# Running the first two units of a retention layer chunk by chunk in six PSUM banks

## What was changed

- Units 0 and 1 of both retention layers run chunk by chunk: unit 0 chunk 0, unit 1 chunk 0, unit 0 chunk 1 and so on (`second_unit`, `ps_val`). Their six results go to banks 2, 4, 6, 3, 5 and 1 (`PAIR_BANK`). ScalarE empties them in the order of `key_evac`, with the split of unit 2's weights between them, and the first five transposes of the first head go to the banks just emptied (`tok_bank`).
- In layer 0, unit 1's weights are loaded after the second chunk of x and split during chunk 0; in both retention layers unit 2's weights are loaded earlier.
- In the attention, TensorE's wait for the state update of the block before (`r_su`) moves behind the three matmuls on `sdh` and `sdl`.
- Rows 0 to 2 of x are reloaded as soon as the last head's blocks 2, 4 and 6 are done, ahead of the first output weights; two rows share a semaphore.

```diff
         tab_ld, page_cp = sem("tab_ld"), sem("page_cp")
-        x_saved, x_back = sem("x_saved"), sems("x_back", KT)
+        x_saved, x_back = sem("x_saved"), sems("x_back", 3)
...
+        PAIRED = (UNIT_AT[0], UNIT_AT[3])
+        PAIR_BANK = {(0, 0): 2, (0, 1): 4, (0, 2): 6, (1, 0): 3, (1, 1): 5, (1, 2): 1}
...
+            for first in PAIRED:
+                if first <= u < first + 2:
+                    return first * NC_ + (2 * c + (u - first) + 1 + CR_PS)
...
             act.wait_ge(w_loaded[j % 2], raw.half(j) * 16 + 16)
-            act.wait_ge(unit_ps, ps_val(unit.at(j), 2) - 2 * NC_ if q is None else out_ps(unit, q))
+            act.wait_ge(unit_ps, ps_val(unit.at(j) - 2, 2) if q is None else out_ps(unit, q))
...
+        def pair_bank(u, j, c):
+            return bank[PAIR_BANK[j, c]] if j < 2 and u - j in PAIRED else unit_bank(j, c)
...
                     pe.wait_ge(w_lo, w_val(unit, j, 0))
-                pe.wait_ge(unit_ev, (ev_val(unit.at(j), c) if q is None else out_ev(unit, q)) - 2)
-            out = (unit_bank(j, c) if q is None else bank[q % 2])[:, 0:w]
+                if q is None and j < 2 and unit.at(0) in PAIRED:
+                    if (j, c) == (1, 2):
+                        pe.wait_ge(unit_ev, unit.at(0) * NC_ + CR)
+                else:
+                    pe.wait_ge(unit_ev, (ev_val(unit.at(j), c) if q is None else out_ev(unit, q)) - 2)
+            out = (pair_bank(unit.at(j), j, c) if q is None else bank[q % 2])[:, 0:w]
...
             if back is not None and c == 0 and j < AWAY_ROWS:
-                dve.wait_ge(x_back[j], back)
+                dve.wait_ge(x_back[j // 2], back)
...
                     sp.dma_start(ident[:, :], A["c_ident"]).then_inc(const_ld, 16)
+                if c == 1:
+                    load_w(sp, Pos(0), 1, w_block(A["ret_w_in"][0], 0, KT, RQK + P))
...
                 unit_chunk(pe, Pos(0), 0, c, 0, ks=range(6, KT), new_h=True)
+                second_unit(pe, 0, c)
...
                     fill_high(act, 0, c, range(k, k + 1))
-                if c == 1:
+                if c == 0:
...
                 for j in range(2, 10):
-                    weights(h, (j,))
+                    if h or j > 2:
+                        weights(h, (j,))
...
                 sp.wait_ge(tab_ld, 16)
-            weights(0, (0, 1) if lay else (1,))
+            weights(0, (0, 1, 2) if lay else (2,))
...
             head(RH - 1)
+            for k in range(3):
+                sp.wait_ge(r_st, done(8 * RH * (j_ + 1) - 8 + 2 * k + 2))
+                x_reload(sp, lay, k)
...
                             stage_load(sp, st, f, k0, j)
-                        if lay in (0, 3):
-                            x_reload(sp, lay, j)
...
                 for j in range(2 if x == 0 else 0, KT):
-                    if lay in (0, 3) and x == 0 and j < AWAY_ROWS:
-                        x_reload(sp, lay, j)
+                    if lay in (0, 3) and x == 0 and j + 1 < AWAY_ROWS:
+                        x_reload(sp, lay, j + 1)
...
             src = A["x_cols"][k * P:(k + 1) * P, :] if lay == 0 else x_d[k:k + 1, :, :].rearrange("a p t -> (a p) t")
-            sp.dma_start(xT[:, k, :], src).then_inc(x_back[k], 16)
+            sp.dma_start(xT[:, k, :], src).then_inc(x_back[k // 2], 16)
...
                     norm_pe(pe, lay + 1, 2)
-                    first_unit(pe, lay + 1, 1)
-                    first_unit(pe, lay + 1, 2)
+                    if UNIT_AT[lay + 1] in PAIRED:
+                        second_unit(pe, lay + 1, 0)
+                    for c in (1, 2):
+                        first_unit(pe, lay + 1, c)
+                        if UNIT_AT[lay + 1] in PAIRED:
+                            second_unit(pe, lay + 1, c)
...
+        def second_unit(pe, lay, c):
+            unit_chunk(pe, Pos(UNIT_AT[lay]), 1, c, FILL_AT[lay])
...
                 for q, (j, c) in enumerate(out_order(more or final)):
-                    residual_dve(dve, unit, q, j, c, final, sqb, sqn, 16 * (lay // 3 + 1) if lay in (0, 3) and x == 0 else None)
+                    residual_dve(dve, unit, q, j, c, final, sqb, sqn, 32 * (lay // 3 + 1) if lay in (0, 3) and x == 0 else None)
...
+        def tok_bank(first, s):
...
+            js, cs = divmod(s - 1, NC_)
+            return bank[PAIR_BANK[js, cs]] if first and s <= 5 else TR
...
                     j, c = divmod(s, NC_)
-                    if not (first and j == 0):
+                    if not (first and j < 2):
...
                         pe.wait_ge(unit_ev, ev_val(unit.at(js), cs))
-                        pe.wait_ge(r_te, prior(ntr.at(s - 1)))
+                        if not (first and 2 <= s <= 5):
+                            pe.wait_ge(r_te, prior(ntr.at(s - 1)))
+                        out = tok_bank(first, s)
...
                             src = kT[:, js, b * P:b * P + w] if js < 2 else kvc[:, (s - 1) % 2, b * P - c0:b * P - c0 + w]
-                            last = nc.tensor.transpose(TR[0:w, b * P - c0:b * P - c0 + P], src, ident[:, :])
+                            last = nc.tensor.transpose(out[0:w, b * P - c0:b * P - c0 + P], src, ident[:, :])
...
                         pe.wait_ge(r_on, prior(n8.at(r)))
-                        pe.wait_ge(r_su, prior(n8.at(r)))
...
                         last = nc.tensor.matmul(OB[:, :], sdl[:, r % 2, :], vth[:, r, :], start=False, stop=(r == 0))
+                        pe.wait_ge(r_su, prior(n8.at(r)))
...
+                def key_evac(j, c):
+                    c0, w = CHUNKS[c]
+                    act.wait_ge(unit_ps, ps_val(unit.at(j), c))
+                    act.activation(kT[:, j, c0:c0 + w], pair_bank(unit.at(j), j, c)[:, 0:w], ACT.Copy,
+                                   scale=RDK ** -0.5).then_inc(unit_ev, 1)
...
                     c0, w = CHUNKS[c]
-                    if c == 0 and not (first and j == 0):
+                    if c == 0 and not (first and j < 2):
...
                     src = unit_bank(j, c)[:, 0:w]
-                    act.wait_ge(unit_ps, ps_val(unit.at(j), c))
+                    if j >= 2:
+                        act.wait_ge(unit_ps, ps_val(unit.at(j), c))
...
                             act.wait_ge(r_fo, prior(n1.at(0)))
-                        act.activation(kT[:, j, c0:c0 + w], src, ACT.Copy, scale=RDK ** -0.5).then_inc(unit_ev, 1)
+                        if not first:
+                            key_evac(j, c)
+                        elif s == 0:
+                            key_evac(0, 0)
+                            key_evac(0, 1)
+                            split_hi(act, unit, raw, 2)
+                            key_evac(0, 2)
+                            for x in range(NC_):
+                                key_evac(1, x)
...
                         act.wait_ge(r_tr, done(ntr.at(s - 1)))
-                        tok = TR[:, 0:nb * P].rearrange("p (b n) -> p b n", b=nb)
+                        tok = tok_bank(first, s)[:, 0:nb * P].rearrange("p (b n) -> p b n", b=nb)
...
                         dve.wait_ge(r_hi, done(n18.at(s - 1)))
-                        src = TR[:, 0:nb * P].rearrange("p (b n) -> p b n", b=nb)
+                        src = tok_bank(h == 0, s)[:, 0:nb * P].rearrange("p (b n) -> p b n", b=nb)
...
```

## What the kernel has to compute

```python
def retention_chunk(S0, qkv, lg):
    ...
    s = jnp.einsum('bihd,bjhd->bhij', q, k) * decay
    o = jnp.einsum('bhij,bjhv->bihv', s, v)
    ...
    o = o + jnp.einsum('bihd,bhdv->bihv', q, S0) * q_dec[None, :, :, None]
    ...
    S = jnp.exp(C * lg)[None, :, None, None] * S0 + jnp.einsum('bjhd,bjhv->bhdv', k * k_dec[None, :, :, None], v)
    return S, o

def retention_branch(h, S0, w_in, w_out):
    B, T, _ = h.shape
    q, k, v, g = jnp.split(h @ w_in, [RET_QK, 2 * RET_QK, 2 * RET_QK + RET_V], axis=-1)
    ...
    S, o = lax.scan(lambda S, c: retention_chunk(S, c, lg), S0.astype(jnp.float32),
                    (to_chunks(q), to_chunks(k), to_chunks(v)))
    o = jnp.moveaxis(o, 0, 1).reshape(B, T, RET_HEADS, RET_DV)
    o = rms_norm(o).reshape(B, T, RET_V).astype(h.dtype)
    return (o * jax.nn.silu(g)) @ w_out, S

def reference(...):
    ...
    for i in range(DEPTH):
        kind, j = i % N_MIXERS, i // N_MIXERS
        hp = rms_norm(xp, norm_g[i])
        hs = rms_norm(xs, norm_g[i])
        if kind == 0:
            S0 = jnp.zeros((Bp, RET_HEADS, RET_DK, RET_DV), jnp.float32)
            op, Sp = retention_branch(hp, S0, ret_w_in[j], ret_w_out[j])
            os_, Ss = retention_branch(hs, state_ret[j], ret_w_in[j], ret_w_out[j])
        ...
        xp = xp + op.astype(xp.dtype)
        xs = xs + os_.astype(xs.dtype)
```

## Baseline

| | |
|---|---|
| time before | 3273.43 us, median of 3 runs (3272.81 to 3280.8) |
| the profiled execution | 3276.99 us, its span 3275.2 us |
| PE busy | 3120.3 us (95% of the span) |
| PEld busy | 2838.0 us (87%) |
| DVE busy | 1372.2 us (42%) |
| ACT busy | 1267.7 us (39%) |
| POOL busy | 561.9 us (17%) |
| granted TensorE clock, mean | 0.986 |

### Profiler output for the unedited kernel

How to read it: one execution, slowest core, us unless ns; L and a number is a source line. 1 busy time by engine, 2 the same in 40 slices (tenths; PEclk the granted TensorE clock), 3 DMA queues, 4 the chain that set the end, 5 groups by cost and what they waited for, 6 DMA issues and landing times.

```text
span 3275.2 us, 51546 instructions
## 1 busy us (share of the span) xinstructions
PE 3120.3 (95%) x19978; PEld 2838.0 (87%) x19978; DVE 1372.2 (42%) x3480; ACT 1267.7 (39%) x2709; POOL 561.9 (17%) x432
## 2 busy tenths in 40 slices
PE   6999999998998999999979899989799999999899
PEld 4989898997997888888859899979798989899799
DVE  3241514226344444444445777763524151422631
ACT  4332423334234555455543455532433332333321
POOL 1112021111211111011101223222111211111121
PEclk8999999999999999999999999999999999999999
DMA  5848586776413444444453122232234242425742
GB/s 164 256 151 248 168 245 194 213 240 224 145 56 116 139 136 155 142 147 143 141 187 100 34 64 63 64 106 82 63 125 129 88 148 89 151 78 163 240 138 80
DMA packets 531892, 459.78 MB, mean 140 GB/s; under 512 B 25091, under 2 KB 464387, under 8 KB 531651
## 3 DMA queue, kind: packets, MB, share of 16 engines
q1 hardware_dynamic: 425570, 334.75, 32.8%
q10 hardware_dynamic: 106080, 121.74, 10.8%
HBM read 354.39 MB, written 169.14 MB: 160 GB/s over the span
## 4 chain that ended last, share of the span: by engine, by line
PE 79%; DVE 10%; issue 4%; ACT 4%; DMA 2%; ACTq 1%; SPq 1%; POOL 0%; DVEq 0%
PE psum L301 20%; PE psum L302 20%; PE psum L303 20%; PE psum L959 3%; PE psum L1419 2%; DVE Hl L341 2%; PE psum L1392 2%; DVE hraw L385 2%; PE psum L936 1%; DVE hraw L435 1%; PE psum L1408 1%; PE psum L1931 1%; PE psum L1462 1%; PE psum L976 1%; PE psum L1431 1%
## 5 line engine op out<-in xcount | busy, mean ns | idle before, releaser
L301 PE MATMUL psum<-Hh,Wh 128*128 128x384 f32 (+1 forms) x4896 | 1633.6, 334 | 92.9 <-DVE Hl L341 31.6
L302 PE MATMUL psum<-Hl,Wh 128*128 128x384 f32 (+1 forms) x4896 | 1574.7, 322 | 0.0
L303 PE MATMUL psum<-Hh,Wl 128*128 128x384 f32 (+1 forms) x4896 | 1574.0, 321 | 0.0
L301 PEld LDWEIGHTS psum<-Hh,Wh 128*128 128x128 f32 x4896 | 931.5, 190 | 147.7 <-issue 55.0
L257 POOL TENSOR_TENSOR Wl<-wraw,Wh 128x512 fp32r<-128x512 f32 (+1 forms) x416 | 533.3, 1303 | 2518.3 <-ACT Wh L248 2517.2
L302 PEld LDWEIGHTS psum<-Hl,Wh 128*128 128x128 f32 x4896 | 932.3, 190 | 6.2 <-issue 0.3
L303 PEld LDWEIGHTS psum<-Hh,Wl 128*128 128x128 f32 x4896 | 930.2, 190 | 0.0
L248 ACT ACTIVATE Wh<-wraw 128x512 fp32r<-128x512 f32 (+1 forms) x416 | 235.1, 615 | 267.3 <-PE psum L303 148.2
L445 DVE TENSOR_TENSOR xT<-psum,xT 128x384 f32<-128x384 f32 x168 | 86.3, 514 | 294.8 <-PE psum L303 294.1
L334 ACT ACTIVATE Hh<-hraw 128x384 fp32r<-128x384 f32 (+1 forms) x252 | 116.5, 489 | 153.8 <-DVE hraw L435 82.4
L1020 ACT ACTIVATE hraw<-psum 128x384 f32<-128x384 f32 (+1 forms) x96 | 44.0, 458 | 279.3 <-PE psum L303 279.3
(11 more groups left out here) (212 smaller groups left out, 3164.7 us busy)
## 6 DMA issues: line engine op xcount, KB each, us to landing
wraw<-in_ret_w_in SPq DMA_DIRECT2D x96, 512.0 KB, 4.4
scratch_kc<-in_cache_kt SPq DMA_DIRECT2D x64, 512.0 KB, 6.4
scratch_vc<-in_cache_vt SPq DMA_DIRECT2D x64, 512.0 KB, 6.7
arena<-in_state_ret ACTq DMA_DIRECT2D x64, 512.0 KB, 6.9
out_ret_state_sample<-arena ACTq DMA_DIRECT2D x64, 512.0 KB, 5.1
arena<-scratch_kc SPq DMA_DIRECT2D x64, 512.0 KB, 4.3
arena<-scratch_vc SPq DMA_DIRECT2D x64, 512.0 KB, 4.5
scratch_on<-arena ACTq DMA_DIRECT2D x78, 256.0 KB, 2.4
```

The source lines that it names most:

```text
L301: nc.tensor.matmul(out, hi, xh, start=(k == 0), stop=False)
L302: nc.tensor.matmul(out, hi, xl, start=False, stop=False)
L303: last = nc.tensor.matmul(out, lo, xh, start=False, stop=(k == kt - 1))
```

## Expected

TensorE is busy for 95% of the span, so time is won only where it idles. Savings of 14, 11, 9 and 2 us sum to 36 us: 3273 - 36 = 3237 us; predicted 3238 us, range 3227 to 3256 us.

## Timing with the edit

Run time went down by 1.5%.

The kernel with the change takes 3224.38 us (median of 4 runs, 3220.96 to 3228.7) against 3274.26 us before, measured beside it (4 runs): a ratio of 0.9845, 95% interval 0.9833 to 0.9857, so 49.9 us less. The forecast was 3238 us with a range from 3227 to 3256 us.

What follows compares the result with a forecast made beforehand.

Steps and rivals of the forecast that it cites:

- the starts: Start of layers 0 and 3: unit 1 runs in TensorE's gaps and no bank must come free, saving 14 and 11 us.
- the state wait: TensorE waits 13.2 us in 24 places for VectorE's state update; three matmuls going ahead of it save 9 us.
- the reloads: Three rows of x come back before the output's loads are issued; of 22.3 us residual waits, 2 us counted.
- the late one: VectorE at the state update: being late there, it takes part of the gain back, so 9 us are counted.
- slow case: Load queue's new waits hold back output weights, each output phase starts 20 us or more late: about 3290 us; slower 0.03.

## Looking back

### Why the prediction was right in kind and too small

The forecast was faster by 36 us, to 3238 us, with a range from 3227 to 3256 us. The kernel became faster by 49.9 us, to 3224.4 us. At the starts and at the state wait the forecast had the right mechanism; the reloads paid by another way than it thought. Every term of the sum was too small, the state wait's by far the most.

**The main cause.** About 27 us, over half of the gain, come from the first two units of both retention layers: with these alone the kernel took 3248.0 us against 3275.2 us. While ScalarE and VectorE made the normalised chunks, TensorE had only unit 0 to run, and its last chunk stood 6.5 us (5.6 us in layer 3) for an evacuation (the emptying of its PSUM bank) that came only behind ScalarE's own tiles. The timeline of ScalarE before, at the end of that wait:

```profile
56.51 0.42 ACT L334 ACTIVATE Hh<-hraw 128x264 fp32r<-128x264 f32 x1 [0.45 <-DVE hraw L385]
56.84 0.85 ACT L1017 ACTIVATE arena<-psum 128x384 f32<-128x384 f32 x2
```

Now unit 1 runs in the gaps, in banks of its own, and unit 2 starts at 60.2 us instead of 77.0 us. The forecast put this at 14 and 11 us, together 25; 27.2 us were measured. It had unit 2 begin near 63 us, counting on the last low tile when it came before; that tile itself was ready at 55.2 us instead of 57.5 us (0.7 us of this was there at the layer's first tile). With the banks free but unit 1 behind unit 0, the kernel took 13.8 us more than with the whole change, so filling the gaps is about half of this gain. The Trainium skill ("Perfetto Trace Analysis", Optimization Strategy) says that where the most-contended engine changes over time, interleaving those regimes may improve performance; the runs agree, with the 13.8 us.

**The step that failed: the state wait.** In the kernel before TensorE stood idle 13.2 us in 24 places, waiting for VectorE's state update (`r_su`) ahead of three matmuls that do not need it. The forecast took these 13.2 us and cut them to 9 us, because VectorE was "the late one" and would take part back. With the wait put back alone the kernel took 3242.1 us against 3225.5 us with the whole change: 16.5 us. The mechanism was right and both of its sizes were wrong.
- The idle time was not the cost of a stop. A matmul's record lasts longer than the step to the next one: 264 columns stand as 0.28 us and follow one another every 0.12 us. Ahead of the state wait stand four transposes; the last one's record lasts 0.27 us, but without a stop the next matmul starts 0.03 us after it. Idle time is counted from the end of the last record, so each of the 24 stops looked 0.24 us shorter than it was: from start to start they cost 19.0 us, not 13.2 us. The idle row of the weight load at the same 24 places, 18.2 us, was nearer.
- Less came back than the forecast took off: 1.9 us, not 4.2 us. The three matmuls that now go ahead hold 0.79 us, and from the last transpose VectorE kept TensorE 0.82 us each time, on average; so nearly all of it is hidden. As an idle row of TensorE only 0.3 us are left, in one place. From start to start, the 64 places took 308.0 us before and 291.0 us after: 17.0 us, near the 16.5 us of the runs.

The Trainium skill ("Perfetto Trace Analysis", Identifying the Most-Contended Engine) says that matmul busy time is no good measure of headroom, as matmuls are pipelined, and names the weight loads' busy share as one of the better ones. In this trace the two differ, at 95% and 87% of the span before, and at the 24 stops the weight load's idle time came nearer to the cost than the matmul's.

**The reloads.** The forecast gave them 2 us, as TensorE's waits on the residual's sums, 22.3 us over all layers, were mostly not for the reload. What paid is the load behind them in the queue: the third chunk of the output's input was issued behind the reloads (in layer 0 behind one whose issue alone took 5.0 us), and VectorE waited 8.0 us for it in the two output phases, now 3.3 us. VectorE's residual sums stand behind that chunk, so TensorE's wait on them fell too, from 22.3 to 17.6 us. With the old state wait, the kernel without the early reloads took 5.9 us longer than with them, with 5.3 us more of VectorE's wait. The forecast's slow case, output weights held back by the new waits, did not come: TensorE's waits on the low parts of weights were 7.0 us before and 6.7 us after. Nor does its sum come out: two output phases 20 us late cost 40 us and end at 3277 us, not 3290 us.

**The sum.** The parts were put on one after the other, so they add up to the whole by construction: 27.2 us for the units, 5.9 us for the reloads on top, 16.5 us for the state wait on top, 49.6 us in all, where the forecast had 25, 2 and 9 us. The state wait was short by 7.5 us, the reloads by 3.9 us and the starts by 2.2 us; with the state wait's term right the forecast would have been about 3230 us. The starts' 2.2 us are no more than the spread of the runs. Not separated by a run: how much of the starts' gain is the granted clock, which rose there too.

### What to carry to other kernels

Price a stop of TensorE from the start of the matmul before it to the start of the one behind it, less what that step takes without a stop, not by the idle time that stands between two records. A wait on the path can be hidden nearly whole if as much independent work can go ahead of it as the other engine is late; look at that lateness before you discount the gain. Where a layer's start makes its operands chunk by chunk, run a second unit on each chunk if banks are free for it; and when a transfer is moved in a full queue, ask which transfer behind it lands earlier.

### What was not expected of the hardware

The granted clock of TensorE rose at the end of both starts. In the kernel before, with the engine stopping and starting, the busy time by stretch (PE, PEld, DVE, ACT, POOL; granted clock, DMA) was

```profile
40.00:60.00 20.00, 12.86 (x44) 9.91 (x44) 14.19 (x33) 10.90 (x27) 2.94 (x2) 0.71 0.45 132
60.00:80.00 20.00, 18.49 (x117) 18.21 (x117) 2.96 (x5) 6.25 (x13) 4.04 (x4) 0.94 0.46 133
```

and after, with TensorE busy for 18.7 of the 20 us,

```profile
40.00:60.00 20.00, 18.73 (x120) 17.30 (x119) 13.23 (x32) 12.09 (x30) 2.54 (x2) 1.00 0.24 70
60.00:80.00 20.00, 20.00 (x129) 19.86 (x128) 4.76 (x10) 7.00 (x16) 5.08 (x4) 1.00 0.99 286
```

A mean of 0.71 is a mix of the two levels, 1.2 and 2.4 GHz; 1.00 is 2.4 GHz throughout. In the same way layer 3's start went from 0.83 to 1.00. Before, unit 0's third chunk began at 57.4 us behind the 6.5 us stop, and there the clock was the lower level throughout:

```profile
57.30:62.20 4.90, 4.84 (x22) 4.84 (x23) 0.69 (x2) 0.39 (x2) 0.00 (x0) 0.50 0.45 129
```

Its matmuls of 264 columns started 0.22 us apart until 62.2 us, where they were 0.12 us apart after that. So a gap can cost its own length and then some slower matmuls behind it: here some 2 us, an estimate from 20 steps that were 0.10 us longer each. Not every gap had to be filled for it. With the banks free but unit 1 behind unit 0, stops of 0.24 us were left between the low tiles, and yet the same stretch had

```profile
40.00:60.00 20.00, 16.48 (x80) 13.36 (x79) 12.49 (x30) 10.02 (x24) 2.53 (x2) 0.94 0.21 62
```

and layer 3's start 1.00. Nor did the clock rise everywhere: from 20 to 40 us it was 0.83 before and 0.74 after (0.83 in another execution of the kernel after), and over the whole span 0.986 and 0.987. This is read from the traces; no run held the gaps and changed the clock.
